# Forget-gate attention: twelve value jobs and twelve query and key jobs as three rounded products each

**Profile.** How to read it: one execution, slowest core, us unless ns; L and a number is a source line. 1 busy time by engine, 2 the same in 40 slices (tenths; PEclk the granted TensorE clock), 3 DMA queues, 4 the chain that set the end, 5 groups by cost and what they waited for, 6 DMA issues and landing times.

```text
span 2689.5 us, 45217 instructions
## 1 busy us (share of the span) xinstructions
PE 2572.9 (96%) x18906; PEld 1870.0 (70%) x18906; DVE 1369.1 (51%) x2698; ACT 786.5 (29%) x1496; POOL 141.4 (5%) x172
## 2 busy tenths in 40 slices
PE   7999989999999988999999999999999999999998
PEld 7999878999999877999766643333367884333333
DVE  7884664786784554764233414433354631344323
ACT  4341454344332353432243211111133331111110
POOL 0000820000000550000000000000000000000000
PEclk9999989999999998999899999999999999999999
DMA  9877311775776420555221499999982247999998
GB/s 374 311 278 269 147 49 64 265 299 204 291 294 232 173 79 3 219 220 188 79 95 63 188 422 427 428 427 428 428 332 79 109 169 324 427 428 427 427 428 343
DMA packets 72643, 701.54 MB, mean 261 GB/s; under 512 B 8816, under 2 KB 11504, under 8 KB 11760
## 3 DMA queue, kind: packets, MB, share of 16 engines
q1 hardware_dynamic: 72432, 698.54, 64.4%
HBM read 697.46 MB, written 1.05 MB: 260 GB/s over the span
## 4 chain that ended last, share of the span: by engine, by line
PE 83%; DMA 10%; DVE 3%; ACT 2%; issue 1%; SPq 0%; DVEq 0%; ACTq 0%
PE ps L1475 13%; DMA ring<-slabs 10%; PE ps L926 10%; PE ps L1707 9%; PE ps L1708 9%; PE ps L1706 9%; PE ps L1500 6%; PE ps L917 4%; PE ps L1515 4%; PE ps L1270 2%; PE ps L1685 1%; PE ps L908 1%; PE ps L1713 1%; PE ps L893 1%; PE ps L1148 1%
## 5 line engine op out<-in xcount | busy, mean ns | idle before, releaser
L1707 PE MATMUL ps<-arena_parts 128*128 128x256 f32 x2032 | 571.5, 281 | 0.0
L1706 PE MATMUL ps<-arena_parts 128*128 128x256 f32 x2032 | 571.0, 281 | 0.0
L1708 PE MATMUL ps<-arena_parts,ring_parts 128*128 128x256 f32 x2032 | 570.0, 280 | 0.0
L1708 PEld LDWEIGHTS ps<-arena_parts,ring_parts 128*128 128x128 f32 x2032 | 387.9, 191 | 0.0
L1706 PEld LDWEIGHTS ps<-arena_parts 128*128 128x128 f32 x2032 | 382.1, 188 | 0.2
L1707 PEld LDWEIGHTS ps<-arena_parts 128*128 128x128 f32 x2032 | 381.9, 188 | 0.2
L3488 DVE TENSOR_TENSOR ring_parts<-ring,arena_parts 128x2048 fp32r<-128x2048 f32 x140 | 319.2, 2290 | 110.7 <-ACT arena_parts L1901 110.4
L1901 ACT CAST arena_parts<-ring 128x2048 fp32r<-128x2048 f32 x140 | 265.7, 1906 | 296.8 <-DMA ring<-slabs 290.1
L926 PE MATMUL ps<-h,ring 128*128 128x256 f32 (+1 forms) x1152 | 265.9, 387 | 2.0 <-DVE h L3480 1.8
L1475 PE MATMUL ps<-ring,arena 128*64 128x512 f32 x1088 | 248.8, 600 | 19.5 <-DMA ring<-slabs 13.8
L3312 DVE TENSOR_TENSOR x<-ps,x 128x544 f32<-128x544 f32 x256 | 173.5, 719 | 163.0 <-PE ps L1515 110.7
(11 more groups left out here) (434 smaller groups left out, 2984.8 us busy)
## 6 DMA issues: line engine op xcount, KB each, us to landing
ring<-slabs SPq DMA_DIRECT2D x278, 1024.0 KB, 5.3
ring<-slabs SPq DMA_DIRECT2D x128, 2048.0 KB, 16.4
more<-slabs SPq DMA_DIRECT2D x60, 2048.0 KB, 16.3
more<-slabs SPq DMA_DIRECT2D x4, 1024.0 KB, 24.6
arena<-aside SPq DMA_DIRECT2D x2, 1024.0 KB, 13.5
h<-aside SPq DMA_DIRECT2D x2, 1024.0 KB, 7.6
x<-xT SPq DMA_DIRECT2D x1, 1024.0 KB, 5.7
outT<-x SPq DMA_DIRECT2D x4, 256.0 KB, 2.6
```

What stands on the lines that cost most here:

```text
L1706: nc.tensor.matmul(out, w_hi, v_hi, start=start, stop=False, skip_group_check=True)
L1707: nc.tensor.matmul(out, w_hi, v_lo, start=False, stop=False, skip_group_check=True)
L1708: return nc.tensor.matmul(out, w_lo, v_hi, start=False, stop=stop, skip_group_check=True)
```

**Starting point.**

- time, median of 3 runs: 2692.2 us (2691.43 to 2700.76)
- profiled execution: 2691.32 us, span 2689.5 us
- mean granted TensorE clock: 0.982
- busy share: PE, PEld, DVE, ACT, POOL: 96%, 70%, 51%, 29%, 5%
- chain that ended last: PE 83%, DMA 10%, DVE 3%, ACT 2%, issue 1%
- forget-gate stage, first to last projection: about 1292 to 1508 us of the span

**Reference program.**

```python
def fox_attention(h, w_in, b_f, g_q, g_k, w_out):
    q, k, v, f_logit = jnp.split(h @ w_in, [D_MODEL, 2 * D_MODEL, 3 * D_MODEL], axis=-1)
    q = rms_norm_2(q.reshape(bsz, length, FOX_HEADS, FOX_HEAD_DIM), g_q)
    k = rms_norm_2(k.reshape(bsz, length, FOX_HEADS, FOX_HEAD_DIM), g_k)
    v = v.reshape(bsz, length, FOX_HEADS, FOX_HEAD_DIM)
    log_f = jax.nn.log_sigmoid(f_logit.astype(jnp.float32) + b_f.astype(jnp.float32))
    ...
        s = jnp.einsum('bhqd,bhkd->bhqk', qi, kh).astype(jnp.float32) * scale
        s = s + ci[..., :, None] - cum[:, :, None, :]
        ...
        p = jax.nn.softmax(jnp.where(mask, s, NEG_INF), axis=-1)
        return jnp.einsum('bhqk,bhkd->bhqd', p.astype(vh.dtype), vh)
    ...
    return o @ w_out
```

**Change tried.** The value jobs, and the query and key jobs of the last three groups, use `thirds`. ScalarE casts h to a rounded copy, and VectorE subtracts it to get the rest. For each weight piece (`m0` to `m11`: half slabs of query and key; `w0` to `w3`: whole value slabs) ScalarE casts to the rounded part, into spare places of the arena or the first two buffers of `more`; the rest overwrites the slab in place, by VectorE for `w0` and `w1` and by GpSimd for all others. The casts inside attention stand after the exponentials of the next unit (`FOX_CASTS`). As `more` is now in use, the queue waits for the last value slab's release before it loads the next stage's slabs there. VectorE's old `fox_half` is only renamed `fox_add`.

```diff
--- before.py
+++ after.py
@@ -188,6 +188,15 @@
             24: ("r7", "h7")}
 FOX_SQUARE = {6: (8,), 7: (9,), 8: (10,), 9: (11,), 12: (12,), 13: (13,), 14: (14,), 15: (15,)}
 FOX_BANK7 = [f"s{d}" for d in range(4)] + [w for n in sorted(FOX_FILL) for w in FOX_FILL[n] if w[0] in "sr"]
+
+
+FOX_CASTS = {0: ("m4",), 1: ("m5",), 2: ("m6",), 3: ("m7",), 4: ("w2",), 6: ("m8",), 7: ("m9",), 8: ("m10",), 9: ("m11",),
+             10: ("w3",)}
+
+
+def fox_casts(n):
+
+    return [(w[0], int(w[1:])) for w in FOX_CASTS.get(n, ())]
 
 
 def fox_work(n):
@@ -503,7 +512,7 @@
         ring, ring_parts = twice("ring", [P, RING, SLAB])
         x = sb("x", [P, KC, T2])
         h = sb("h", [P, KC, T2])
-        more = sb("more", [P, 4, SLAB])
+        more, more_parts = twice("more", [P, 4, SLAB])
         wide = more[:, 2:4, :].rearrange("p n w -> p (n w)")
         sq = wide[:, 0:KC * T2].rearrange("p (k n) -> p k n", k=KC)
         hid = wide[:, KC * T2:(KC + 4) * T2].rearrange("p (a b n) -> p a b n", a=2, b=2)
@@ -537,6 +546,7 @@
 
         s = {n: sem(n) for n in (
             "consts", "tables_in", "x_in", "meta_in", "pos_in", "cond_ready", "cond_rows", "cond_wide", "table_ready", "act_chain", "dve_chain",
+            "fox_h_hi", "fox_h_lo", "fox_half_hi", "fox_half_lo", "fox_whole_hi", "fox_whole_dve", "fox_whole_pool",
             "sq_ready", "ss_ready", "rstd_ready", "h_mul", "h_ready", "ada_sum", "w_hi", "w_lo",
             "h_hi", "h_lo", "hq_hi", "hq_lo",
             "up_done", "silu_done", "hid_done", "y_done", "y_added", "aside_in", "proj_done", "proj_act",
@@ -606,6 +616,8 @@
             moe_at = {at - 6 * NE + 2: q for q, (at, st) in enumerate(zip(edges, stages)) if st[0] == "moe"}
             for i in range(len(plan)):
                 if i in moe_at:
+                    if stages[moe_at[i]] == ("moe", 0):
+                        sp.wait_ge(s[free[i - 5][0]], free[i - 5][1])
                     load(i + 8)
                 if i - 8 in moe_at:
                     continue
@@ -809,6 +821,25 @@
             return [i for i in split_slabs if slab_at[q] <= i < slab_at[q + 1]] if st[0] in ("ffn", "hg") else []
 
         hq_hi, hq_lo = part(HQ_H, KC, T2), part(HQ_H + KC * T2, KC, T2)
+        fox_h_hi, fox_h_lo = part(7904, KC, T2), part(15144, KC, T2)
+
+        def fox_half_job(m):
+
+            return 7 * (m // 4 + 1) + m % 4
+
+        def fox_half_hi(m):
+
+            return part((10080, 19848, 20872, 21896)[m % 4], KC, P)
+
+        def fox_whole_hi(g):
+
+            return more_parts[:, g % 2, :].rearrange("p (k n) -> p k n", k=KC)
+
+        def fox_half(q, m, whole):
+
+            _, _, sl, c0, _ = stage_jobs(stages[q])[fox_half_job(m)]
+            i = nth_slab(stages[q], slab_at[q], sl)
+            return i, whole[:, place[i], :].rearrange("p (k n) -> p k n", k=KC)[:, :, c0:c0 + P]
 
         def norm_of(st):
 
@@ -913,9 +944,28 @@
                         width = {"vtok": P, "gba": 32}.get(kind, COLS)
                         if kind == "gba":
                             wt = ring[:, place[nth_slab(st, slab, sl)], 0:KC * 32].rearrange("p (k n) -> p k n", k=KC)
+                        if kind == "fv":
+                            g = idx[0]
+                            pe.wait_ge(s["fox_h_lo"], 2)
+                            name = "fox_whole_dve" if g < 2 else "fox_whole_pool"
+                            pe.wait_ge(s[name], g % 2 + 1)
+                            hi, lo = fox_whole_hi(g), low_view(nth_slab(st, slab, sl))
+                            ts = slice(at, at + size)
+                            for k in range(KC):
+                                mm = thirds(ps[0:size, b, 0:width], fox_h_hi[:, k, ts], fox_h_lo[:, k, ts], hi[:, k],
+                                            lo[:, k], k == 0, k == KC - 1)
+                            mm.then_inc(s["proj_done"], 1)
+                            continue
                         for k in range(KC):
                             mm = nc.tensor.matmul(ps[0:size, b, 0:width], rhs[:, k, at:at + size],
                                                   wt[:, k, c0:c0 + width], start=(k == 0), stop=(k == KC - 1))
+                    elif kind == "fq" and i >= 7:
+                        m = 4 * (i // 7 - 1) + i % 7
+                        pe.wait_ge(s["fox_h_lo"], 2)
+                        pe.wait_ge(s["fox_half_lo"], m + 1)
+                        hi, (_, lo) = fox_half_hi(m), fox_half(q, m, ring_parts)
+                        for k in range(KC):
+                            mm = thirds(bank(b, n), hi[:, k], lo[:, k], fox_h_hi[:, k], fox_h_lo[:, k], k == 0, k == KC - 1)
                     else:
                         ks = range(KC)
                         if kind == "out" and st[0] in ("mix", "fox"):
@@ -2120,6 +2170,22 @@
                 await_("act", q, "fln", d)
                 mark(nc.scalar.activation(sq[:, d % 8, :], sq[:, d % 8, :], ACT.Exp, scale=-0.5), q, "frn", d)
 
+            def half_hi(q, m):
+
+                i, half = fox_half(q, m, ring)
+                slab_here(act, i)
+                if m >= 4:
+                    act.wait_ge(s["proj_done"], job_at[q] + fox_half_job(m - 4) + 1)
+                nc.scalar.copy(fox_half_hi(m), half).then_inc(s["fox_half_hi"], 1)
+
+            def whole_hi(q, g):
+
+                i = slab_at[q] + 3 * g + 2
+                slab_here(act, i)
+                if g >= 2:
+                    act.wait_ge(s["proj_done"], job_at[q] + 7 * (g - 2) + 7)
+                nc.scalar.copy(fox_whole_hi(g), slab_view(i)).then_inc(s["fox_whole_hi"], 1)
+
             def value_in(q, job, i):
                 idx = stage_jobs(("fox",))[i][1]
                 act.wait_ge(s["proj_done"], job + i + 1)
@@ -2516,8 +2582,17 @@
                 elif st[0] == "fox":
                     job = job_at[q]
                     nc.scalar.preload_act_table_set("natural_log_exp_and_others")
+                    for e in range(2):
+                        act.wait_ge(s["h_mul"], n_h - KC + 4 * e + 4)
+                        nc.scalar.copy(fox_h_hi[:, 4 * e:4 * e + 4], h[:, 4 * e:4 * e + 4]).then_inc(s["fox_h_hi"], 1)
+                    whole_hi(q, 0)
+                    half_hi(q, 0)
+                    half_hi(q, 1)
                     for d in range(4):
                         square(q, d)
+                        if d < 2:
+                            half_hi(q, 2 + d)
+                    whole_hi(q, 1)
                     fox_forget(q)
                     await_("dve", q, "zero")
                     for d in range(3):
@@ -2536,6 +2611,8 @@
                             exp(n_unit + 1)
                         for d in FOX_SQUARE.get(n_unit, ()):
                             square(q, d)
+                        for what, m in fox_casts(n_unit):
+                            (half_hi if what == "m" else whole_hi)(q, m)
                         for what, i in fox_work(n_unit):
                             if what == "j" and stage_jobs(st)[i][0] == "fv":
                                 value_in(q, job, i)
@@ -2577,6 +2654,26 @@
                 if st[0] == "mix":
                     for c in range(12):
                         conv(q, st[1], c)
+
+            def fox_low(q, what, m):
+
+                if what == "w":
+                    pool.wait_ge(s["fox_whole_hi"], m + 1)
+                    i = slab_at[q] + 3 * m + 2
+                    nc.gpsimd.tensor_tensor(low_view(i), slab_view(i), fox_whole_hi(m).bitcast(F32), ALU.subtract)\
+                        .then_inc(s["fox_whole_pool"], 1)
+                    return
+                pool.wait_ge(s["fox_half_hi"], m + 1)
+                nc.gpsimd.tensor_tensor(fox_half(q, m, ring_parts)[1], fox_half(q, m, ring)[1], fox_half_hi(m).bitcast(F32),
+                                        ALU.subtract).then_inc(s["fox_half_lo"], 1)
+
+            for q, st in enumerate(stages):
+                if st[0] == "fox":
+                    for m in range(4):
+                        fox_low(q, "m", m)
+                    for n_unit in range(24):
+                        for what, m in fox_casts(n_unit):
+                            fox_low(q, what, m)
 
         @block.vector
         def _(dve):
@@ -2993,7 +3090,14 @@
                 dve.wait_ge(s["proj_done"], i + 1)
                 nc.vector.tensor_copy(fox_chunk(d), bank(i % 2, T2)).then_inc(s["proj_dve"], 1)
 
-            def fox_half(q, job, c):
+            def fox_whole_low(q, g):
+
+                dve.wait_ge(s["fox_whole_hi"], g + 1)
+                i = slab_at[q] + 3 * g + 2
+                nc.vector.tensor_tensor(low_view(i), slab_view(i), fox_whole_hi(g).bitcast(F32), ALU.subtract)\
+                    .then_inc(s["fox_whole_dve"], 1)
+
+            def fox_add(q, job, c):
 
                 i = job + 28 + c
                 dve.wait_ge(s["proj_done"], i + 1)
@@ -3653,8 +3757,15 @@
                     else:
```

(11 more changed lines are left out.)

**Predicted.** TensorE was taken to set the pace in the forget-gate stage. Shorter products save 20 us, less 1 us for a wait ahead of attention and 7 us for waits inside it: net 12 us, predicted 2680 us, range 2673 to 2689.

**After the run.** About level: a run takes 0.19% more time than it did.

| | before | after |
|---|---|---|
| median of 20 runs each | 2691.44 us (2685.12 to 2700.76) | 2696.02 us (2691.91 to 2703.66) |
| ratio, 95% interval | | 1.0019 [1.0011, 1.0027] |
| span of the profiled execution | 2689.5 us | 2694.0 us |
| mean granted TensorE clock | 0.982 | 0.978 |

The change makes the kernel slower by about 5 us. The products themselves did get as short as forecast; the time was lost in two other places.

A forecast was written before the change was run, and what follows sets the result against it.

The forecast's parts named there:

- The price of the new products: Forget-gate stage, TensorE: value job 2.80 us, query or key job 2.98, from 3.65 and 3.67 to 3.86; 20 us less altogether.
- The work ahead of attention: Ahead of attention: VectorE's splitting of h (about 2.4 us) precedes the first bank copy, so the third job waits about 1 us.
- GpSimd as a free helper: Forget-gate stage: GpSimd, otherwise idle, subtracts a half slab in about 3 us with several units of slack; no cost charged.
- Waits from shorter jobs and ScalarE's casts: Inside attention: jobs 0.9 us shorter and ten casts added to ScalarE's queue expose waits in some units; 7 us allowed.
- The rival that it named: Attention: each ScalarE cast and GpSimd subtraction holds the chain fully; over 25 us returns, about 2699 us; no separate chance given.

**Why the prediction was wrong.**

The prediction was 2680 us, a gain of 12 us; the kernel became 5 us slower. The two causes are these. **The ten subtractions that GpSimd makes inside attention cost 12.65 us**, nearly all that the shorter products bring, and **TensorE's program is about 408 instructions longer, which costs 5.3 us at the entry of the first expert stage**, over 200 us behind the first changed instruction. The forget-gate stage, taken from the norm ahead of it to the next norm, adds up like this: 14.8 us gained by the new products less the work ahead of attention, 12.65 lost by the subtractions and 1.7 by the casts, which leaves the 0.5 us by which it shrank (217.9 to 217.4). The entry's 5.3 us turn that into a loss.

- *The price of the new products.* It said that a job of eight takes 2.80 us (values) or 2.98 us (queries and keys) in place of 3.65 and 3.67 to 3.86. Right: the starts lie 0.35 and 0.37 us apart, 2.8 and 2.96 us for eight. With all products changed but no splitting inside attention, the stage shrank from 217.9 to 203.1 us, by 14.8 (16.5 counted from an earlier norm, as the clock in front of the stage differed), and the kernel to 0.9953 of its time. The forecast for this case was 20 us less 1. Part of the gap is in the price of the old value jobs: 3.65 us was taken for all twelve, and those ahead of attention with 128 tokens took 3.45.
- *The work ahead of attention.* It allowed 1 us, the third job's wait for VectorE. That wait was 3.42 us, and the 32 records behind it took 9.23 us; in the kernel before, 32 such records took about 7.4 us and waited for nothing. From the norm to the first forget-gate sums the stretch grew from 36.1 to 37.5 us, although three value jobs had got shorter. GpSimd was busy with four half slabs, and VectorE's two subtractions of h took 4.65 us. With every subtraction on VectorE they took 2.49 us, the wait was 1.26 and the stretch 35.2.
- *GpSimd as a free helper.* The forecast gave GpSimd's subtractions no cost, as they had several units of time until they were needed. This is the step that failed. GpSimd's time was sized well (about 3 us for a half slab was forecast, 2.37 measured) and the slack was there, as TensorE never waited for GpSimd in attention; but the sum asked only when its result is needed, and not what it does to VectorE meanwhile. A VectorE instruction of 0.17 us took 4.35, five norms of 0.50 us took 1.6 to 1.9, each in the loop from maximum to exponential to transposes. TensorE then idled, 11.9 us of the first 80 us of attention, and its granted clock was 0.89 there on average. Without the subtractions it idled 6.2 us, the clock was 1.00 and the stage 12.65 us shorter.
- *Waits from shorter jobs and ScalarE's casts.* The 7 us allowed were put on the wrong items. Ten casts of 1.0 and 1.9 us cost 1.7 us of the stage together (3.2 counted from the earlier norm), and the shorter jobs showed next to no cost of their own: with casts but without subtractions TensorE idled 6.2 us of 80, and 5.5 before the change. Putting the casts behind ScalarE's other work made the stage 3.7 us longer, as the subtractions then fell on the softmax.
- *Moving the subtractions is no cure as tried.* On VectorE they do not block but stand in the same loop; the stage took 219.2 us, no less than with GpSimd. Subtractions on GpSimd added to the kernel before cost nothing (217.9 us), but they were shorter (1.89 and 3.52 us in place of 2.37 and 4.50), came at somewhat other moments and held VectorE for about half as long in all. Shown is thus that the cost is the subtractions', on either engine. That they cost it by standing in VectorE's way fits the waits; that the old, longer jobs would have hidden them is argued and not shown.
- *The rival that it named.* If each cast and each subtraction held the attention chain for its full length, over 25 us were to come back and the time was to be about 2699 us. That is near the measured 2696, but partly by luck: the ten subtractions, 28.0 us long together, cost 12.65, the casts 1.7, and 5.3 us came from the entry, which the rival did not have.
- *The entry of the expert stage* was in no term. TensorE ran three records of the branch it had jumped to, idled 1.85 us, and worked the next 5 us at a granted clock of 0.50. Moving the code by 104 more instructions that never run removed this (ratio to the kernel before 0.9996 instead of 1.0019), and moving the code of the kernel before by 408 produced it (33.8 us from the norm to the second group of products before, 38.5 moved). What the chip does in the gaps stays open. With the stall removed the change is worth nothing measurable, in either direction: 0.9996 with an interval of 0.9987 to 1.0005.

**What to carry to other kernels.**

Before giving elementwise work to an idle GpSimd, look at which VectorE instructions lie in the critical loop at that time: one long GpSimd instruction can hold a tiny one for its full length (here one of 4.50 us held one of 0.17 for 4.35), so it may pay to cut it short or to place it where VectorE is not awaited. Neither was reached here: the one other placement that was tried, casts and with them subtractions later in each unit, made the stage 3.7 us longer. When products that serve as cover get shorter, price every helper in the loop again. After a change of code size, look at the places behind jumps in both traces before looking for a reason in the data: here 408 instructions that never run added 4.8 us behind one jump. When two traces are compared from one mark to another, look at the clock just ahead of the first mark: here, at 0.70 to 0.73 in place of 0.56 to 0.57, it moved a mark by about 1.5 us.

**What the hardware showed that was not expected.**

- A VectorE instruction on 16x2 elements was held 4.35 us by a GpSimd subtraction of 4.50 us.
- The position of unchanged code was worth 5.3 us at one jump: two gaps of 1.92 and 1.85 us in which TensorE waited for nothing that the profile shows, then 5 us at a granted clock of 0.50. Like gaps, 1.88 and 2.12 us, came in the old kernel once its code was moved by as much, with a clock of 0.67 in the same 5 us.
- On GpSimd a subtraction of 1024 columns with a rounded result took 2.37 us and one of 2048 took 4.50; VectorE took 1.22 and 2.28 us. With a plain fp32 result and one tensor as both operands GpSimd took 1.89 us for 1024 columns.
